# Order of the expert products in a mixture-of-experts stage: gate and up of one expert next to each other

**Trace summary.** One profiled execution on the slowest core, in us unless ns is written; L12 is line 12 of the kernel. 1 busy time (PEld: TensorE's weight loads), 2 busy tenths in 40 slices (PEclk: granted clock), 3 DMA queues, 4 the chain that ended last, 5 costly groups with the idle time before them and its releaser, 6 DMA issues.

```text
span 1347.3 us, 28832 instructions
## 1 busy us (share of the span) xinstructions
PE 1284.8 (95%) x12945; PEld 752.2 (56%) x12946; DVE 214.8 (16%) x592; ACT 125.3 (9%) x249; POOL 19.4 (1%) x107
## 2 busy tenths in 40 slices
PE   6999999999999699999899999999999999999985
PEld 3777788877886543346555534665343555343553
DVE  0298200000004501010110201002010002010002
ACT  2201310000002310000001000001000001000002
POOL 1000000000002000000000000000000000000000
PEclk9899999999999799999999999999999999999998
DMA  9999467656436299999998999999999999999992
GB/s 335 408 404 383 162 247 247 218 168 232 171 125 249 97 411 417 419 420 423 419 387 335 353 369 423 390 378 419 414 418 420 423 418 418 418 418 419 422 421 109
DMA packets 87886, 462.25 MB, mean 343 GB/s; under 512 B 8747, under 2 KB 12119, under 8 KB 52663
## 3 DMA queue, kind: packets, MB, share of 16 engines
q1 hardware_dynamic: 85937, 456.41, 85.1%
q10 hardware_dynamic: 1814, 3.85, 0.8%
HBM read 458.94 MB, written 2.24 MB: 342 GB/s over the span
## 4 chain that ended last, share of the span: by engine, by line
PE 83%; DMA 11%; issue 2%; DVE 2%; ACT 1%; POOL 1%; SPq 0%; DVEq 0%; ACTq 0%; POOLq 0%
PE bank L1610 36%; PE bank L1366 25%; PE bank L1632 11%; DMA ring<-in_w_exp_down_dram 11%; PE bank L1335 2%; PE bank L1558 2%; PE bank L1664 1%; PE bank L1581 1%; PE bank L1323 1%; PE bank L1264 1%; PE bank L1488 0%; SPq L502 0%; DVE xT L924 0%; ACT MIX L857 0%; PE bank L1502 0%
## 5 line engine op out<-in xcount | busy, mean ns | idle before, releaser
L1610 PE MATMUL bank<-ring,HT 128*32 128x512 f32 (+1 forms) x5376 | 512.6, 541 | 5.1 <-issue 2.7
L1610 PEld LDWEIGHTS bank<-ring,HT 128*32 128x32 f32 x5376 | 190.5, 110 | 315.2 <-issue 303.4
L1366 PE MATMUL bank<-HT,ring 128*128 128x264 f32 x1024 | 234.2, 390 | 2.5 <-POOL HT L594 2.5
L1366 PEld LDWEIGHTS bank<-HT,ring 128*128 128x128 f32 x1024 | 195.4, 192 | 44.5 <-issue 11.1
L1632 PE MATMUL bank<-ring,hid_t 128*32 128x256 f32 x2560 | 149.1, 379 | 1.6 <-DMA ring<-in_w_exp_down_dram 1.6
L1632 PEld LDWEIGHTS bank<-ring,hid_t 128*32 128x32 f32 x2560 | 85.7, 110 | 55.8 <-issue 4.6
L1366 PE MATMUL bank<-BIG,ring 128*128 128x264 f32 x480 | 108.0, 386 | 0.0
L1366 PEld LDWEIGHTS bank<-BIG,ring 128*128 128x128 f32 x480 | 91.1, 190 | 15.5
L1632 PE MATMUL bank<-ring,COND 128*32 128x256 f32 x1568 | 89.6, 380 | 10.4 <-DMA ring<-in_w_exp_down_dram 10.4
L1632 PEld LDWEIGHTS bank<-ring,COND 128*32 128x32 f32 x1568 | 50.0, 110 | 48.5 <-DMA ring<-in_w_exp_down_dram 18.5
L1200 DVE TENSOR_TENSOR hid_t<-bank,hid_t 128x512 f32<-128x512 f32 (+1 forms) x22 | 14.1, 643 | 365.3 <-PE bank L1610 364.6
(11 more groups left out here) (224 smaller groups left out, 525.8 us busy)
## 6 DMA issues: line engine op xcount, KB each, us to landing
ring<-in_w_exp_gate_dram SPq DMA_DIRECT2D x64, 1024.0 KB, 14.3
ring<-in_w_exp_up_dram SPq DMA_DIRECT2D x64, 1024.0 KB, 15.6
ring<-in_w_exp_down_dram SPq DMA_DIRECT2D x64, 1024.0 KB, 23.6
ring<-in_w_ada_dram SPq DMA_DIRECT2D x48, 1024.0 KB, 11.7
ring<-in_w_exp_gate_dram SPq DMA_DIRECT2D x64, 768.0 KB, 15.7
ring<-in_w_exp_up_dram SPq DMA_DIRECT2D x64, 768.0 KB, 14.1
ring<-in_w_exp_down_dram SPq DMA_DIRECT2D x32, 1536.0 KB, 25.3
ring<-in_w_in_dram SPq DMA_DIRECT2D x10, 1024.0 KB, 24.7
```

The source lines that it names most:

```text
L1366: ins = t_.matmul(banks_of[label][:, 0:NT], w[:, k, f * P:(f + 1) * P], src(k0 + k), start=(k0 + k == 0), stop=(k0 + k == k_tiles - 1))
L1610: ins = t_.matmul(bank[GATE_BANKS[role][g]][i * GRP:(i + 1) * GRP, 0:cols], xg[:, k, c0:c0 + GRP], w[:, i, :], start=(k == 0), stop=(k == ...
```

**Old kernel.**

| what | before |
|---|---|
| time, median of three | 1348.67 us |
| the profiled execution: own time, span | 1349.01 us, 1347.3 us |
| TensorE busy | 1284.8 us, 95% |
| VectorE, ScalarE busy | 16%, 9% |
| HBM read | 458.94 MB, mean 342 GB/s over the span |
| TensorE waiting on the loads of the down weights, 440 to 673 us | 3.3 us in 6 waits |
| the same, 917 to 1120 us | 1.9 us in 2 waits |
| the same, 1120 to 1332 us | 6.8 us in 10 waits (on up weights 2.4 us in 5) |
| SyncE waiting for the router's flags | 34.6 us, once |

**Reference program.**

```python
def swiglu(h, w_gate, w_up, w_down):
    return (jax.nn.silu(h @ w_gate) * (h @ w_up)) @ w_down
# moe_swiglu: each token goes to the two most probable of 8 experts;
# per expert w_gate, w_up are (1024, 3584) and w_down is (3584, 1024), f32
logits = xt @ w_router + b_router
probs = jax.nn.softmax(logits, axis=-1)
top_p, top_e = lax.top_k(probs, TOP_K)
top_p = top_p / jnp.sum(top_p, axis=-1, keepdims=True)
# out[token] += p * swiglu(x[token], w_gate[e], w_up[e], w_down[e])
```

**Change tried.** The order of the phases within a pair becomes an explicit list. Where the products of both experts alternated (large gate, small gate, large up, small up, and again for the other column part), gate and up of one expert now follow each other. The down products keep their order: large, small, large, small, each with one half. The small expert's first load is number 16 of the first pair and no longer number 8, and the wait for the flags moves with it. The transposes stay in the same product and at the same steps of it.

```diff
 HALVES = {"large": (0, 1), "small": (1, 0)}
-PHASES = tuple((role, kind, HALVES[role][f])
-               for kind, f in (("gate", 0), ("up", 0), ("gate", 1), ("up", 1), ("down", 0), ("down", 1)) for role in ROLES)
+ORDER = (("large", "gate", 0), ("large", "up", 0), ("small", "gate", 0), ("small", "up", 0),
+         ("large", "gate", 1), ("large", "up", 1), ("small", "gate", 1), ("small", "up", 1),
+         ("large", "down", 0), ("small", "down", 0), ("large", "down", 1), ("small", "down", 1))
+PHASES = tuple((role, kind, HALVES[role][f]) for role, kind, f in ORDER)
+FIRST_SMALL = DT * [role for role, _, _ in ORDER].index("small")
...
-                    if first and n == DT:
+                    if first and n == FIRST_SMALL:
                         sp.wait_ge(on("flags_ready"), 1)
                         experts.append(expert_at(1))
...
-                for s in range(2):
-                    large = [("large", s, g) for g in range(count["large"])]
-                    before_it = [("small", s - 1, g) for g in range(count["small"])] if s else []
-                    expand("large", "gate", s, {3: before_it})
-                    expand("small", "gate", s, {})
-                    expand("large", "up", s, {})
-                    expand("small", "up", s, {early: large[:3], late: large[3:]})
-                down("large", 0, {4: [("small", 1, g) for g in range(count["small"])]})
-                down("small", 0, {})
-                down("large", 1, {})
-                down("small", 1, {})
+                turns = {(role, s): [(role, s, g) for g in range(count[role])] for role in ROLES for s in range(2)}
+                for role, kind, s in ORDER:
+                    if kind == "down":
+                        down(role, s, {4: turns["small", 1]} if (role, s) == ("large", 0) else {})
+                    elif (role, kind) == ("small", "up"):
+                        expand(role, kind, s, {early: turns["large", s][:3], late: turns["large", s][3:]})
+                    else:
+                        expand(role, kind, s, {3: turns["small", 0]} if (role, kind, s) == ("large", "gate", 1) else {})
```

**Effect.** Run time stayed within half a per cent, up by 0.28%.

With the change the kernel takes 1350.47 us, the median of 20 runs (1348.27 to 1357.0), against 1347.36 us (20 runs, 1342.91 to 1350.37) before it. The ratio is 1.0028 with a 95% interval of 1.0019 to 1.0036: a loss of about 3 us, small but clear of the noise. The profiled execution took 1351.27 us with a span of 1349.5 us.

A forecast was written before the change was run, and what follows sets the result against it. Weights' stream and TensorE bind in turn; 5 us of lost lead plus 1.5 us of silu waits, less a first-pair gain of at most 3.3 us, was stated as +2 to +4 us: 1351.5 us, range 1344 to 1360 us.

The forecast's parts named there:

- The two limits: Weights' stream binds pairs of three and two groups at 420 GB/s; TensorE binds the five-group second pair, DMA 362 and 390.
- The lead that is not handed over: Second pair ends about 2 MB less ahead, costing 5 us that the stream-bound last two pairs can't recover.
- lumps: 1 MB loads: five groups take 4.4 us, one group 0.9, stream 2.5; 16 in a row fill, then drain the ring.
- No recovery: In the last two pairs, bound by the stream, the 5 us of lost lead can't be recovered.
- The prefetch: First pair: 16 loads ahead of the flags only fill earlier what was full in time; gain at most 3.3 us.
- The silu waits: One-group expert in the second pair: two waits for silu, now uncovered, add about 1.5 us.

**Why the prediction was right.**

The prediction was +2 to +4 us, 1351.5 us in all; it came out at +3.1 us and 1350.47 us. The main cause of the loss is the new order in the second pair, and there in its second set of products (gate and up of the column part that comes second). It leaves the ring about 2 MB emptier when that pair ends, and the last two pairs, which the stream of weights limits, take 420.3 us after 414.9. With that order in the second pair alone the kernel took 1355.7 us, 8.8 us more than the kernel before in the same series (1346.95 us); with it everywhere else it took 1344.09 us, 2.9 us less. With it in the second set of products of every pair it took 1353.42 us, with it in the first set 1345.17 us.

**The two limits.** The prediction said that the stream of weights binds in the pairs of three and two groups, and TensorE in the pair of five and one. That held. In the last two pairs, up to 1210 us, the stream runs at 417 to 420 GB/s before and after the change, and the chain of waits ends on a load of down weights. In the second pair, where the stream falls to 362 GB/s before and to 334 GB/s after, TensorE never waits for a load. TensorE's busy share would not have told the two apart: before the change it is 97% in a stretch of the stream-bound third pair (116.15 of 120 us) and 97% in one of the second (104.10 of 107 us). The Trainium skill's Perfetto Trace Analysis, in its introduction, calls matmul busy time a bad measure of how near a kernel is to its limit, because matmuls are pipelined. The two shares agree that it is a bad measure here; the reason that the page gives is not something they show.

**The lead that is not handed over.** This was the step that carried the forecast: the second pair would end with the ring about 2 MB less ahead, worth 5 us that the stream can't recover. Measured, the last two pairs take 420.3 us after 414.9, 5.5 us more. The stretches of the stream bear out most of the size. In the second pair the stream moved 3.8 MB less from 673 to 838 us (28 GB/s less over 107 us and 14 less over 58 us) and 2.4 MB more from 838 to 917 us: 1.4 MB behind. It had come in 0.8 MB ahead, and the pair ends 3.1 us sooner, in which the stream would have moved 1.3 MB. Together that is 1.9 MB less at hand when the third pair begins, or 4.5 us at 420 GB/s; the other 1.0 us is not accounted for. Of the 1.9 MB, 1.3 MB is only the earlier end of the pair: a head start that a part limited by the stream does not keep.

The same sum can be made for every kernel, from the megabytes that its DMA engines moved from 404 to 917 us and the end of its second pair, at 0.42 MB per us:

| new order of gate and up | moved, 404 to 917 us | second pair ends | less at hand than before | last two pairs |
|---|---|---|---|---|
| nowhere (before) | 188.1 MB | 910.65 us | | 414.9 us |
| everywhere (the change) | 187.5 MB | 907.58 us | 1.9 MB | 420.3 us |
| in the second pair alone | 185.8 MB | 911.71 us | 1.9 MB | 420.4 us |
| in the second set of products alone | 188.5 MB | 905.16 us | 1.9 MB | 420.0 us |
| everywhere but in the second pair | 190.7 MB | 904.52 us | 0.0 MB | 416.1 us |
| in the first set of products alone | 189.3 MB | 907.53 us | 0.2 MB | 416.0 us |

The last two pairs are slow in just the three kernels whose second pair hands over 1.9 MB less, and with the new order in the second pair alone the stream itself is 2.3 MB behind and no head start enters.

**How lumps make that.** In the second set of products a load for the five-group expert is 0.75 MB and takes TensorE 40 matmuls, by 10.46/128 us each an estimated 3.3 us, while the stream brings it in 1.9 us. While 16 such loads are used, the ring fills and the stream stands still, 236 GB/s from 810 to 820 us. Then the one-group expert uses 16 loads of 1 MB, each in 8 matmuls of 77.44/711 us, an estimated 0.9 us, faster than the stream brings one (2.5 us). In the order of before such a turn is 8 loads and not 16, and the stream stood still, held by a full ring, as late as 900 to 908 us (273 GB/s), right before the third pair. After the change it is not held again: it runs at 420 GB/s from 838 to 917 us, trying to catch up. The set of products that comes last decides. With gate and up adjoining only in the second set, the last two pairs take 420.0 us and the kernel 1353.42 us; adjoining only in the first set, they take 416.0 us and the kernel 1345.17 us.

**No recovery.** That a stream at 417 to 421 GB/s has no reserve is what both traces show: no stretch of 60 us or more is above 422. The Trainium skill's DMA: Bandwidth & Descriptors, in Where 436 GB/s comes from, puts the ceiling of the 16 ports into SBUF at 435.2 GB/s, but says that transfers from HBM are held by a lower limit of about 358 GB/s. The stream of this kernel comes from HBM and runs at 420 GB/s, 97% of the first figure and above the second, so here the measurement decides for the first.

**The prefetch.** The prediction said that sending 16 loads out ahead of the router only fills earlier what was full in time, and gives back at most 3.3 us. The stream does move 5.9 MB early (424 GB/s instead of 2 from 438 to 452 us), and by 585 us 0.8 MB of that is left. TensorE's waits for down weights in the first pair fall from 3.3 to 2.5 us, and the pair from 201.0 to 199.4 us. In the two other kernels that load 16 ahead (the new order everywhere but in the second pair, or in the first set alone) it takes 198.8 and 198.7 us, and in the two that load 8 (the new order in the second pair alone, or in the second set alone) 200.9 and 201.1 us, so 1.6 to 2.3 us is its worth.

**The silu waits.** About 1.5 us was forecast for the one-group expert, whose up product now follows at once on its gate product in the same bank. The waits of TensorE in the second pair after the change show 1.4 us:

```profile
PE bank L1613 <- ACT COND L824: 1.4, 2, 0.8
PE bank L1561 <- DVE tmp L928: 1.3, 1, 1.3
```

They lengthen the second pair a little, but can't explain the loss, which lies in the last two pairs: the changed kernel's second pair, with these waits in it, is shorter than before (242.8 us after 244.3).

**How the sum came out.** The terms of the prediction were 5 us for the lead and 1.5 us for the silu waits, less at most 3.3 us for the prefetch. They give 3.2 to 6.5 us, so the +2 to +4 us that it stated is lower than its own terms. In the two profiles the last two pairs lose 5.5 us, the first pair gains 1.6 us, and the second pair gains 1.45 us where 1.5 us of loss was forecast: +2.4 us in all. The second pair's gain comes from no term of the prediction. A standstill of TensorE of 2.7 us that the kernel before has there is missing after the change; of the six kernels measured, three have it and three have not. So the mechanism was right, and that the total came so close to 1351.5 us is in part luck. How much of the measured 3.1 us hangs on the standstill is open.

**What was mis-sized in the experiments.** The new order in the second pair alone costs more than was expected of it: 8.8 us by the medians, where 3 to 6 us stood. The trace of that kernel accounts for 5.5 us in the last two pairs and 1.8 us in the second. The remaining 1.5 us is no more than a single profile differs from a median: the profiled execution of the kernel before, 1349.01 us, lies 2.1 us above the 1346.95 us of that series.

**What to carry to other kernels.**

When two consumers of one prefetch ring differ in how long they work on a load, alternate them in the shortest turns that the ring allows: a long turn stops the stream in the slow consumer's part and empties the ring in the fast one's. Here, with a ring of 14 MB, turns of 12 MB (slow) and 16 MB (fast) in the second set of products alone cost 5.2 us in the stages behind (420.0 us after 414.9), and turns of 6 and 8 MB there 1.2 us at most; at which length between them the loss begins was not tested. What counts is not whether the pair itself waits, but how full the ring is when a stage begins that the stream limits; look for the stream's last standstill before it, since a megabyte that is missing then is paid at the end. A prefetch ahead of a decision is worth only what the ring could not have taken in anyway before its first use.

**What was not expected of the hardware.**

At the start of the second pair TensorE stood still for 2.6 to 2.7 us, 13 matmuls into the first product of the five-group code, in three of the six kernels: before, with the new order in the second pair alone, and with it in the first set of products alone. The waits of TensorE in the second pair before the change show it as a wait for nothing in the profile:

```profile
PE bank L1610 <- issue: 2.7, 1, 2.7
PE bank L1558 <- DVE tmp L925: 2.2, 1, 2.2
```

In the other three kernels it is missing. From the gathering to the last down product, less the silu waits, the second pair takes 235.9 to 237.7 us in the kernels with it and 234.2 to 234.5 us in those without. It doesn't follow the order of the products, each kernel has only one profile, and its cause is open. It isn't the cause of the slower last two pairs: of the three kernels in which these take 420 us, one has it and two have not.

The granted clock dips once near the same point in the traces before and after the change: to 0.60 from 672 to 676 us after the change, when TensorE had been busy for 1.71 of the 4 us before, and to 0.81 and 0.76 from 684 to 692 us before it, around the standstill. Those means lie between the two levels of 1.2 and 2.4 GHz. After the change the dip fell into the gathering of the second pair's tokens, which took 9.74 us for the same 48 pieces as before, where it took 8.06 us at a granted clock of 1.00. All three kernels without the standstill have the gathering of 9.74 us, and all three with it that of 8.06 us; whether the two are linked is open.
